# Row factors of a norm: one full-precision product replaced by two rounded-type products over a split diagonal

**Profiler page.** One profiled execution on the slowest core, in us unless ns is written; L12 is line 12 of the kernel. 1 busy time (PEld: TensorE's weight loads), 2 busy tenths in 40 slices (PEclk: granted clock), 3 DMA queues, 4 the chain that ended last, 5 costly groups with the idle time before them and its releaser, 6 DMA issues.

```text
span 2155.1 us, 33535 instructions
## 1 busy us (share of the span) xinstructions
PE 2101.3 (98%) x12545; PEld 1792.9 (83%) x12545; DVE 1545.8 (72%) x2778; ACT 1284.2 (60%) x2155; POOL 68.3 (3%) x47
## 2 busy tenths in 40 slices
PE   8999999999999989999999999999999999999998
PEld 7888988888888867888788886888887888988887
DVE  6777887767766676767777776577766766867676
ACT  6755766555656366655565666455555655666554
POOL 0001000000001300000000001000000000000001
PEclk9999999999999999999999999999999999999999
DMA  7453444554555622555455351245544554445552
GB/s 267 181 205 130 150 186 176 193 188 169 191 197 153 215 89 79 183 198 191 157 192 203 113 186 41 70 165 196 202 150 178 199 196 147 159 154 186 177 204 78
DMA packets 73275, 360.89 MB, mean 167 GB/s; under 512 B 15832, under 2 KB 16600, under 8 KB 42136
## 3 DMA queue, kind: packets, MB, share of 16 engines
q1 hardware_dynamic: 72688, 358.21, 46.2%
q0 software_dynamic: 128, 0.26, 0.1%
q10 hardware_dynamic: 296, 0.27, 0.0%
HBM read 357.67 MB, written 1.05 MB: 166 GB/s over the span
## 4 chain that ended last, share of the span: by engine, by line
PE 84%; DVE 10%; ACT 4%; issue 1%; DMA 0%; POOL 0%; DVEq 0%; ACTq 0%; SPq 0%; POOLq 0%
PE ps L201 82%; DVE WL L119 4%; PE ps L206 2%; ACT work L191 2%; DVE work L119 1%; ACT XBt L191 1%; ACT WH L191 1%; DVE XBt L130 1%; DVE small L130 1%; DVE small L119 1%; DVE work L130 0%; DVE work L156 0%; DVE work L124 0%; DMA ring<-wts 0%; DVE small L126 0%
## 5 line engine op out<-in xcount | busy, mean ns | idle before, releaser
L201 PE MATMUL ps<-XBt,WH 128*128 128x512 f32 (+1 forms) x4144 | 1201.9, 356 | 13.5 <-DVE WL L119 7.1
L119 DVE TENSOR_TENSOR WL<-ring,WH 128x1024 fp32r<-128x1024 f32 x640 | 786.1, 1228 | 355.5 <-ACT WH L191 311.3
L191 ACT ACTIVATE WH<-ring 128x1024 fp32r<-128x1024 f32 x658 | 697.0, 1059 | 332.5 <-PE ps L201 260.9
L201 PE MATMUL ps<-XBt,WL 128*128 128x256 f32 x3352 | 886.9, 280 | 0.0
L201 PEld LDWEIGHTS ps<-XBt,WH 128*128 128x128 f32 x4144 | 719.2, 190 | 122.5 <-DVE XBt L130 9.8
L201 PEld LDWEIGHTS ps<-XBt,WL 128*128 128x128 f32 x3352 | 635.6, 190 | 26.2
L201 PE MATMUL ps<-WH,HHt 128*128 128x512 f32 x712 | 279.3, 392 | 0.9 <-DVE WL L119 0.7
L201 PE MATMUL ps<-WL,HHt 128*128 128x512 f32 x712 | 277.2, 389 | 0.0
L201 PE MATMUL ps<-WH,HLt 128*128 128x512 f32 x712 | 274.6, 389 | 0.0
L191 ACT ACTIVATE work<-ps 128x256 f32<-128x256 f32 (+5 forms) x457 | 184.0, 407 | 77.2 <-PE ps L201 39.2
L191 ACT ACTIVATE work<-work 128x256 f32<-128x256 f32 (+4 forms) x219 | 97.3, 444 | 183.3 <-DVE work L119 180.7
(11 more groups left out here) (138 smaller groups left out, 1142.4 us busy)
## 6 DMA issues: line engine op xcount, KB each, us to landing
ring<-wts SPq DMA_DIRECT2D x240, 1024.0 KB, 5.9
ring<-wts SPq DMA_DIRECT2D x187, 512.0 KB, 3.8
ring<-wts SPq DMA_DIRECT2D x9, 256.0 KB, 5.1
ring<-wts SPq DMA_DIRECT2D x1, 1152.0 KB, 5.0
ct<-cons SPq DMA_DIRECT2D x1, 1086.5 KB, 5.8
Xt<-x SPq DMA_DIRECT2D x4, 256.0 KB, 5.6
out<-Xt SPq DMA_DIRECT2D x4, 256.0 KB, 2.0
work<-wts SPq DMA_DIRECT2D x1, 512.0 KB, 4.7
```

What stands on the lines that cost most here:

```text
L119: self.done(self.e and self.e.tensor_tensor(out, a, b, op), inc)
L191: self.done(self.e and self.e.activation(out, a, f, **kw), inc)
L201: inst = self.e and self.e.matmul(out, l, r, start=start, stop=stop)
```

**Timings so far.**

| | before |
|---|---|
| median of 3 runs | 2155.02 us (2152.52 to 2155.22) |
| the profiled execution's own time | 2156.98 us |
| its span | 2155.1 us |
| TensorE matmul busy | 2101.3 us (98%), 12545 instructions |
| TensorE weight load busy | 1792.9 us (83%) |
| VectorE busy | 1545.8 us (72%), 2778 instructions |
| ScalarE busy | 1284.2 us (60%) |
| chain that ended last | PE 84%, DVE 10%, ACT 4%, issue 1% |
| granted TensorE clock, mean | 0.995 of full speed |

**Computes.**

```python
def rms_norm(x, g):
    xf = x.astype(jnp.float32)
    y = xf * lax.rsqrt(jnp.mean(xf * xf, axis=-1, keepdims=True) + EPS)
    return (y * g.astype(jnp.float32)).astype(x.dtype)

def swiglu(h, w_gu, w_down):
    g, u = jnp.split(h @ w_gu, 2, axis=-1)
    return (jax.nn.silu(g) * u) @ w_down
...
        x = x + 0.5 * swiglu(rms_norm(x, ln_ffn1[i]), ffn1_w_gu[i], ffn1_w_down[i])
        h = rms_norm(x, ln_mix[i])
```

**Change tried.** The diagonal is now made of two tiles of the rounded type: DG, the rounded product of the identity and n_r, and DL, what remains of it, made by one scalar-tensor-tensor instruction for each half. The ones are copied once, at the start, to a tile of the rounded type (ONR). TensorE multiplies ONR by DG and by DL into the same bank, in place of one product of full precision. DG leaves the large work tile, which becomes 256 columns shorter; the new tiles dg and onr have 512 and 128 columns.

```diff
-NW = 20000
+NW = 19744
...
+        dg = sb("dg", [128, 512], R32)
+        onr = sb("onr", [128, 128], R32)
...
+        ONR = onr[:, :]
...
-        DG, RB = work[:, NW - 512:NW - 256], work[:, NW - 256:NW]
+        DG, DL, RB = dg[:, 0:256], dg[:, 256:512], work[:, NW - 256:NW]
...
+        def rows_of(V, t):
+            for i in range(2):
+                V.ts(DG[:, hs(i)], IDN, n_r[:, i:i + 1], None, MUL, None, back=1 + i)
+            for i in range(2):
+                V.stt(DL[:, hs(i)], IDN, n_r[:, i:i + 1], DG[:, hs(i)].bitcast(F32), MUL, SUB, inc=f"{t}.dg" if i else None, back=2)
...
-                    for i in range(2) if rows else ():
-                        V.ts(DG[:, hs(i)], IDN, n_r[:, i:i + 1], None, MUL, None, inc=f"{t}.dg" if i else None, back=1 + i)
+                    if rows:
+                        rows_of(V, t)
...
-                    for i in range(2):
-                        V.ts(DG[:, hs(i)], IDN, n_r[:, i:i + 1], None, MUL, None, inc=f"{t}.dg" if i else None, back=1 + i)
+                    rows_of(V, t)
...
-            P.mm(ps[bank][:, 0:256], ONES, DG, True, True, inc=f"{t}.rb")
+            P.mm(ps[bank][:, 0:256], ONR, DG, True, False)
+            P.mm(ps[bank][:, 0:256], ONR, DL, False, True, inc=f"{t}.rb")
...
         def vector(V):
             V.wait_ge("ct0", "vt")
+            V.cp(ONR, ONES, inc="onr")
```

**Forecast.** It took VectorE, not the 98% busy TensorE, to bound the stage starts. Six starts at 0.6 us (3.6), four at 0.4 to 0.42 and -0.18 for the first mixer made 5.1 us: 2160.0 us, range 2157.0 to 2162.3.

**Effect.** The kernel needs nearly the same time, 0.35% more.

| | before | after |
|---|---|---|
| median | 2155.02 us (2152.52 to 2156.95, 6 runs) | 2162.92 us (2159.68 to 2165.12, 6 runs) |
| ratio to before, 95% interval | | 1.0035 (1.0024 to 1.0047) |
| the profiled execution's own time, its span | 2156.98, 2155.1 us | 2161.54, 2159.7 us |
| mean granted TensorE clock, mean of the runs | 0.9960 (21 later runs of before) | 0.9940 (6 runs) |

A forecast was written before the change was run, and what follows sets the result against it.

The forecast's parts named there:

- TensorE is 98% busy, but the chain at the starts runs through VectorE.: At each feed-forward start the waits run through VectorE, so its added time delays the end; TensorE saves 0.18 us.
- The pair costs 0.6 us a start.: Two new scalar-tensor-tensor instructions of 128 columns on VectorE, estimated 0.3 us each, at each of eleven norms.
- Six starts pay 0.6 each, four pay 0.4, and the first mixer gains 0.18.: Six feed-forward starts 0.6 us; third 0.4, fifth 0.42, two mixers 0.42 each; first mixer, diagonal early, -0.18.
- The sum, 5.1 us.: All eleven starts together: 5.1 us added, 2160 us, 0.23% slower; chance of slower 0.59.
- The strongest way to the other side: New instructions overlap neighbours, 0.4 us a pair: 3.2 us, 2158.2 us, not over 0.2% slower; chance within 0.2% 0.39.

**Why the prediction was right in direction and too low in size.**

The kernel became 0.35% slower (2162.92 us against 2155.02). The main cause is shown: the two scalar-tensor-tensor instructions that make the remainder of the diagonal lie in the chain of waits through VectorE at the starts of the stages. Without them, and with all else of the change in place, the kernel took 2155.9 us against 2156.02 of before; with them alone, beside the old product, 2163.17; with them issued twice, 2172.45. Two steps of the prediction failed: it credited the first mixer with a gain where it pays too, and its sum had no term for TensorE's granted clock, 1.8 us of the 7.5 lost. The second is what took the time out of the range.

- *TensorE is 98% busy, but the chain at the starts runs through VectorE.* Right. TensorE's saving of 0.18 us a start is in the trace (0.66 us became 0.48) and bought nothing that can be seen: the kernel with the two rounded products and no remainder has ratio 0.9999 (0.9990 to 1.0007).
- *The pair costs 0.6 us a start.* A little high: 0.54 us in the chain, 0.52 net, since the first of the pair starts under the second diagonal instruction (519.36, while the diagonals, 0.48 us from 518.97, last to 519.45). This held for the second pair too, when the instructions were issued twice.
- *Six starts pay 0.6 each, four pay 0.4, and the first mixer gains 0.18.* Right for the six in sum, wrong for the mixer. Read from the start of one diagonal to that of the next, in the eight intervals in which the granted clocks don't differ, the kernel after falls behind by 4.44 us where the prediction has 3.82. The six starts at which VectorE is the only limit make 3.56 of it, forecast 3.6; that is in part luck, since one of them reads 0.89 for a reason that is not known and the five others 0.53 on average. The third feed-forward stage reads 0.45, forecast 0.4. The mixer is where the step failed: behind its diagonal the lag grows by 0.43 us where -0.18 was forecast, which is 0.61 of the 0.62 missing. I had taken TensorE's product there for the limit, since before the chain is TensorE's from 206.41 on. The chain before names only the engine that came last, by however little. After, the chain runs through VectorE there, so VectorE had been close behind, by some 0.52 - 0.43 = 0.1 us (an estimate from the lag). The chain of waits from 205 to 230 us, before and then after:

```profile
206.41 17.46 PE ps L201 x142
```
```profile
210.45 0.48 DVE dg L124 x2
210.94 0.53 DVE dg L130 x2
...
213.37 0.44 DVE work L134
...
217.28 2.48 DVE work L130 x6
```

- *The sum, 5.1 us.* The VectorE part measures 11 x 0.52 = 5.7 us, or 11 x 0.555 = 6.1 by the mean of the eight intervals; alone it would have left the time inside the range, at 2160.7 to 2161.1. The step that put the time outside is a term that the sum put at nothing, without a reason: what a longer TensorE wait does to TensorE's granted clock. In the start of the fifth feed-forward stage TensorE waits 1.28 us for a weight split before and 1.80 after. Behind the lengthened wait the granted clock was at its lower level (1.2 GHz) in every profiled kernel that has the remainder there, and it stayed at 2.4 GHz in every one that has not. With the remainder at this start and the next mixer's only, the kernel lost 2.2 us by the ratio (interval 0.2 to 4.1; 3.2 by the medians) where 1.0 us of VectorE time was added; with it at the nine others it lost 4.5 us (2.6 to 6.5) where 4.7 was added. These intervals are wide, and the traces narrow it down: over the fifth stage and the third mixer together, the four kernels with the remainder there fall behind before by 2.7 to 3.8 us, 1.7 to 2.0 us more than the VectorE time, and the three others by nothing (they are 0.1 to 1.0 us ahead). Executions at one clock say the same: at a mean clock of 0.995 the kernel with VectorE's part alone took 2162.7 us and before 2157.0, so without a difference in clock the 5.7 us of VectorE time are all that is left. Over all the clock term is 7.5 - 5.7 = 1.8 us by the ratio.
- The Trainium skill, "TensorE: Matmul & The Clock Gate", part 1, says that "the default state is throttled, and activity releases the throttle", and that how many slow products one kernel has at its start differs from run to run. The traces show the fall behind TensorE's waits, and such a difference far from the start too: the profiled execution of before has a granted clock of 0.89 from 755 to 803 us, that of after 1.00, and that of the kernel without the remainder, otherwise the kernel after, 0.89 again. This hides part of the loss in a comparison of single profiles: they differ by 4.6 us, the medians by 7.9.
- *The strongest way to the other side* (the new pair overlaps its neighbours and costs 0.4 us) was right that there is overlap, of 0.09 us, and wrong in size: the pair adds 0.52 us.

What stays open: how often the clock falls at each of the two starts. Only the mean clock of each execution and one trace of each kernel were read; of the kernel with the remainder at these two starts only, six of eleven executions had a mean clock of 0.996 and took 1.0 us more than before at that clock, the VectorE time alone, and five had 0.992 to 0.994 and took 3.2 us more than those six. The third mixer's start was not tried without the fifth stage's.

**What to carry to other kernels.**

An engine that is 98% busy can be the wrong one to relieve: read which engine the chain passes through in the stretch where the change acts, and price the change by what it adds there, here 0.52 us of VectorE time eleven times against 0.18 us of TensorE time whose saving bought nothing that could be seen. Where the chain names an engine, ask how far behind the next one is before crediting a saving to it. Where the change lengthens a TensorE wait that follows closely on another (here 1.28 to 1.80 us, behind one of 1.17), allow for a term of the granted clock, 1.8 us here, and compare many executions at equal clock rather than two profiles.

**What the runs showed of the hardware.**

- In the four traces in which TensorE waited 1.80 us or more for VectorE, behind a wait of 1.16 to 1.17 us, its granted clock then fell from 2.4 to 1.2 GHz for a stretch; in the four with a wait of 1.27 to 1.28 us there it did not. It does not fall in every execution, as the mean clocks say, and a long wait does not always bring it: after one of 2.45 us in the sparse-attention mixer six products of 128 columns took 1.35 us in the trace of before (from 798.82) and 0.87 in that of after (from 799.95). At the lower clock a product of 256 columns of the rounded type took 0.21 us from start to start in place of 0.12.
- The full-precision product of 256 columns holds TensorE for 0.42 us, 3.5 times a rounded one. The Trainium skill, "FP8 and Floating Point Precision", section "TensorE Precision Notes", gives four passes for it; the trace is near that, a little under, with two matmul records for the one product.
- A scalar-tensor-tensor instruction of 128 columns, written to the rounded type, cost 0.26 us in a row of four beside a length of 0.35 for one; one of 256 columns, read in part from the accumulator, has a length of 0.48.
